# The mixers' output projection as seven block products per pair of tiles, part of them ahead of the last cached page's values

## The edit

Output tiles are taken in pairs. The weights of a pair form a 2 by 2 grid of blocks (512 input features by 128 output features) and the tokens two halves of 160; seven products of blocks (28 matmuls of 160 columns) replace eight. VectorE makes four sums of weight blocks for each pair (`out_sums`, 128x512 each) and four sums of token blocks (`out_tokens`, 128x640 each), some of them inside the page loop's last steps, and combines the products into `x` in ops of 160 columns. Products 1, 2 and 5 of a pair share a bank (`out_early`); seven of those nine for pairs 0 to 2 run in the tail in place of the prompt's tiles, and two in `mixed_out`. `squares` of this norm are woven into the same functions. The values' weights are no longer padded: the two heads of a bank write output partitions 0 to 63 and 64 to 127.

```diff
-    s += [("wuv", 0, 1024)] + [("wo", i, 1024) for i in range(KD)] + [("wq", i, 1024) for i in range(2)]
+    s += [("wuv", 0, 512)] + [("wo", i, 1024) for i in range(KD)] + [("wq", i, 1024) for i in range(2)]
...
+OUT_SUMS = [(0, 0), (1, 0), (2, 0)] + [(q, k) for q in range(3) for k in (1, 3, 2)] + [(3, k) for k in (0, 1, 3, 2)]
...
+        out_w = [[view(3072 + 2048 * i + 512 * n, 512, "p (k c) -> p k c", k=4) for n in range(4)] for i in range(2)]
+        out_w0 = view(7168, 512, "p (k c) -> p k c", k=4)
+        out_t = [v.rearrange("p (k t) -> p k t", k=4) for v in
+                 [view(8042, 640)] + [view(M + 6912 + 640 * n, 640) for n in range(3)]]
+        out_q = [[mix[:, 4 - 4 * f:8 - 4 * f, HALF * t:HALF * t + HALF] for t in range(2)] for f in range(2)]
+        out_e_t = [view(M + 8832 + 480 * i, 480) for i in range(3)]
+        out_e = [v.rearrange("p (a t) -> p a t", a=3) for v in out_e_t]
+        out_p6 = [view(M + 10272 + HALF * i, HALF) for i in range(2)]
+        out_p67 = [view(M + 10592 + HALF * i, HALF) for i in range(2)]
...
+            if which == 1:
+                return banks.emptied("o4", l, m // 2) if m % 2 else on["out_even"].at(l, m // 2 + 1)
+            return banks.emptied("mwo", l, m)
...
-                    if t == NB * GROUPS + 2:
+                    if t % 4 == 1 and 0 <= t // 4 - 2:
+                        cache_values(l, t // 4 - 2)
+                    if t == NB * GROUPS + 1:
                         pe.wait_ge(*on["mix_ssd"].at(l))
                         pe.wait_ge(*on["mix_gla"].at(l))
-                        mixed_out_prompt(l, 0)
-                    if t in (NB * GROUPS + 5, NB * GROUPS + 6):
-                        mixed_out_prompt(l, t - NB * GROUPS - 4)
-                    if t == NB * GROUPS + 1:
+                        out_early(l, 0, 1)
                         cache_max(l, NB - 1)
+                        for j in range(4):
+                            pe.wait_ge(*banks.emptied("ov", l, j))
+                        out_early(l, 0, 2)
+                    if t % 4 == 2 and 0 <= t // 4 - 2:
+                        cache_fold(l, t // 4 - 2)
                     if t % 4 == 2 and 0 <= t // 4 - 1 < NB:
                         cache_max_rows(l, t // 4 - 1)
-                    if t % 4 == 1 and 0 <= t // 4 - 2:
-                        cache_values(l, t // 4 - 2)
-                    if t % 4 == 2 and 0 <= t // 4 - 2:
-                        cache_fold(l, t // 4 - 2)
+                    if t == NB * GROUPS + 2:
+                        out_early(l, 0, 5)
+                        out_early(l, 1, 1)
+                        out_early(l, 1, 2)
+                    if t == NB * GROUPS + 5:
+                        out_early(l, 1, 5)
+                    if t == NB * GROUPS + 6:
+                        out_early(l, 2, 1)
...
-                    mm(b[:, 0:TP], early["wuv"][:, 2 * j, :], olat[:, 2 * j, 0:TP], start=True, stop=False)
-                    mm(b[:, 0:TP], early["wuv"][:, 2 * j + 1, :], olat[:, 2 * j + 1, 0:TP], start=False,
-                       stop=True).then_inc(banks.full("ov", l, j), 1)
-            def mixed_out_prompt(l, m):
...
+                    for hh in range(2):
+                        last = mm(b[64 * hh:64 * hh + 64, 0:TP], early["wuv"][:, 2 * j + hh, :], olat[:, 2 * j + hh, 0:TP], **F)
+                    last.then_inc(banks.full("ov", l, j), 1)
+            def out_early(l, q, p):
+                if p == 1:
+                    banks.open("early", "oe", l, q)
+                    pe.wait_ge(*banks.before("oe", l, q))
+                    early["u"] = slot("wo", 2 * q, "o7", l, q).rearrange("p (k c) -> p k c", k=KD)
+                    early["v", q] = slot("wo", 2 * q + 1, "o4", l, q).rearrange("p (k c) -> p k c", k=KD)
+                if p == 5:
+                    pe.wait_ge(*on["out_tokens"].at(l, 1))
+                    pe.wait_ge(*on["out_sum"].at(l, OUT_SUMS.index((q, 0)) + 1))
+                at, held, moving = {1: (0, early["u"][:, 4:8, :], out_q[0][0]), 5: (1, out_sum(q, 0), out_t[0]),
+                                    2: (2, early["u"][:, 0:4, :], out_q[1][0])}[p]
+                out = banks.of("oe", l, q)[:, HALF * at:HALF * at + HALF]
+                for k in range(4):
+                    last = mm(out, held[:, k, :], moving[:, k, :], start=(k == 0), stop=(k == 3))
+                if p == 5:
+                    last.then_inc(banks.full("oe", l, q), 1)
+            def out_late(l, q):
+                def product(p, held, moving, sums, tokens):
+                    name = f"o{p}"
+                    out = banks.open("out", name, l, q)
+                    pe.wait_ge(*banks.before(name, l, q))
+                    if sums is not None:
+                        pe.wait_ge(*on["out_sum"].at(l, OUT_SUMS.index((q, sums)) + 1))
+                    if tokens and q == 0:
+                        pe.wait_ge(*on["out_tokens"].at(l, tokens))
+                    for k in range(4):
+                        last = mm(out[:, 0:HALF], held[:, k, :], moving[:, k, :], start=(k == 0), stop=(k == 3))
+                    last.then_inc(banks.full(name, l, q), 1)
+                product(3, out_sum(q, 3), out_q[1][1], 3, 0)
+                product(6, out_sum(q, 1), out_t[1], 1, 2)
+                product(7, out_sum(q, 2), out_t[2], 2, 3)
+                product(4, early["v", q][:, 0:4, :], out_t[3], None, 4)
             def mixed_out(l):
-                first_half(l, 3)
                 pe.wait_ge(*banks.emptied("po", l, NB - 1))
-                b = banks.open("mix", "ov_new", l)
+                b = banks.open("late", "ov_new", l)
                 pe.wait_ge(*banks.before("ov_new", l))
                 for j in range(4):
-                    mm(b[:, j * TS:(j + 1) * TS], early["wuv"][:, 2 * j, :], olat[:, 2 * j, TP:T], start=True, stop=False)
-                    last = mm(b[:, j * TS:(j + 1) * TS], early["wuv"][:, 2 * j + 1, :], olat[:, 2 * j + 1, TP:T],
-                              start=False, stop=True)
+                    for hh in range(2):
+                        last = mm(b[64 * hh:64 * hh + 64, j * TS:(j + 1) * TS], early["wuv"][:, 2 * j + hh, :],
+                                  olat[:, 2 * j + hh, TP:T], **F)
                 last.then_inc(banks.full("ov_new", l), 1)
-                first_half(l, 4)
-                for m in (0, 3, 1, 4, 2, 5, 6, 7):
...
-            def first_half(l, m):
...
+                out_early(l, 2, 2)
+                out_early(l, 2, 5)
+                pe.wait_ge(*banks.emptied("ov_new", l))
+                for q in range(OUT_PAIRS):
+                    if q == 3:
+                        for p in (1, 2, 5):
+                            out_early(l, q, p)
+                    out_late(l, q)
...
+                    if t == NB * GROUPS - 4:
+                        out_tokens(l, 0)
+                        dve.wait_ge(stored, 16 * (STORES * l + STORES - 1))
+                    if NB * GROUPS - 4 < t < NB * GROUPS:
+                        out_sums(l, t - NB * GROUPS + 3, (0,))
+                    if t == NB * GROUPS + 1:
+                        out_sums(l, 0, (1,))
+                    if t == NB * GROUPS + 2:
+                        out_sums(l, 0, (3,))
+                    if t == NB * GROUPS + 3:
+                        out_sums(l, 0, (2,))
+                        out_sums(l, 1, (1, 3, 2))
+                        out_early(l, 0)
+                out_early(l, 1)
+            def out_tokens(l, n):
+                (t00, t01), (t10, t11) = out_q
+                a, b = ((t01, t00), (t11, out_t[0]), (t11, t01), (t10, out_t[1]))[n]
+                if n in (1, 3):
+                    dve.wait_ge(on["out_tokens"].sem, on["out_tokens"].n)
+                TTO(out_t[n], a, b, ALU.subtract).then_inc(V.fire(on["out_tokens"]), 1)
+            def out_sums(l, q, which):
+                u, u_here = slot_of(l, "wo", 2 * q)
+                v, v_here = slot_of(l, "wo", 2 * q + 1)
+                u, v = [w[:, :].rearrange("p (k c) -> p k c", k=KD) for w in (u, v)]
+                (u0, u1), (v0, v1) = [(w[:, 4:8, :], w[:, 0:4, :]) for w in (u, v)]
+                if which[0] == 0:
+                    dve.wait_ge(*u_here)
+                    dve.wait_ge(*v_here)
+                if q >= 2 and which[0] == (1, 0)[q - 2]:
+                    dve.wait_ge(*banks.filled("o7", l, q - 2))
+                for k in which:
+                    assert on["out_sum"].n % len(OUT_SUMS) == OUT_SUMS.index((q, k))
+                    a, b, op = ((v0, v1, ALU.add), (out_sum(q, 0), u0, ALU.subtract), (u0, v0, ALU.subtract),
+                                (u1, out_sum(q, 1), ALU.subtract))[k]
+                    if k in (1, 3):
+                        dve.wait_ge(*on["out_sum"].at(l, OUT_SUMS.index((q, k // 2)) + 1))
+                    TTO(out_sum(q, k), a, b, op).then_inc(V.fire(on["out_sum"]), 1)
...
+            def halves(q):
```

(96 more changed lines are left out.)

## What the kernel has to compute

```python
def mla_values(o_lat, w_uv):                 # o_lat: (tokens, 8 heads, 128), w_uv: (128, 8, 64)
    return jnp.einsum('blhc,chv->blhv', o_lat, w_uv)          # 512 features
def trunk_layer(x, ...):
    ...
    # o_mla (512) from the prompt's attention and, for the new tokens, from attention over
    # 16 cached pages of 128 tokens for each of 8 samples; o_ssd (256), o_gla (256)
    x = x + jnp.concatenate([o_mla, o_ssd, o_gla], axis=-1) @ lp['w_o']     # 1024 x 1024
    x = x + mem_attend(rms_norm(x, lp['norm_mem']), mem_k, mem_v, lp)
    ...
```

## Where the time went without the edit

| | before |
|---|---|
| three timed runs, median (lowest to highest) | 1399.95 us (1396.43 to 1403.69) |
| profiled execution's span | 1397.4 us |
| TensorE matmul busy | 1364.9 us (98%) |
| TensorE weight loads busy | 1121.3 us (80%) |
| VectorE busy | 893.7 us (64%) |
| ScalarE busy | 593.9 us (43%) |
| granted TensorE clock around layer 0's tail (340 to 425 us) | 1.00 |

### One profiled run, no edit

The page is one execution under the profiler, slowest core; times in us unless marked ns, Lnnn a source line. Parts: engine busy times, 40 slices in busy tenths (PEclk is TensorE's granted clock), DMA queues, the critical chain, the costliest instruction groups (busy, mean ns, idle before and its releaser), DMA issues.

```text
span 1397.4 us, 23342 instructions
## 1 busy us (share of the span) xinstructions
PE 1364.9 (98%) x8160; PEld 1121.3 (80%) x8160; DVE 893.7 (64%) x1850; ACT 593.9 (43%) x1607; POOL 205.9 (15%) x330
## 2 busy tenths in 40 slices
PE   9999899999998999999999999999999999999999
PEld 6676757777776999999976677677777669999999
DVE  1337558888425878797423574688883358788963
ACT  2166657767325233320012765577762343333200
POOL 1001122211012122220000101212100121222200
PEclk9999999999999999999999997999999999999999
DMA  7332434443044334344433323344430353443442
GB/s 263 124 105 78 165 102 131 123 113 106 1 158 178 134 124 151 126 145 136 148 129 121 107 85 131 119 130 116 119 85 30 136 187 133 140 140 133 140 135 87
DMA packets 79718, 175.24 MB, mean 125 GB/s; under 512 B 11793, under 2 KB 46130, under 8 KB 78706
## 3 DMA queue, kind: packets, MB, share of 16 engines
q1 hardware_dynamic: 75952, 164.11, 35.9%
q0 software_dynamic: 3360, 9.18, 2.1%
q10 hardware_dynamic: 290, 0.45, 0.1%
HBM read 167.42 MB, written 6.29 MB: 124 GB/s over the span
## 4 chain that ended last, share of the span: by engine, by line
PE 62%; DVE 24%; ACT 9%; issue 3%; DMA 1%; SPq 1%; DVEq 0%
PE pair L517 13%; PE pair L887 8%; DVE area L1695 8%; PE pair L888 8%; PE pair L1169 8%; ACT area L1891 4%; PE pair L1004 3%; PE bank L1169 3%; PE bank L923 2%; DVE area L1713 2%; DVE area L1719 2%; PE pair L894 2%; ACT area L1897 2%; PE pair L979 2%; DVE area L1711 2%
## 5 line engine op out<-in xcount | busy, mean ns | idle before, releaser
L517 PE MATMUL pair<-xg,slot 128*128 128x320 f32 x768 | 213.9, 436 | 2.0 <-DMA slot<-in_weights 1.9
L517 PEld LDWEIGHTS pair<-xg,slot 128*128 128x128 f32 x768 | 145.7, 191 | 65.8 <-issue 4.6
L1564 DVE TENSOR_REDUCE small<-sq 128x8 f32<-128x512 f32 x256 | 168.0, 681 | 46.7 <-ACT sq L2130 45.5
L2130 ACT ACTIVATE sq<-pair 128x512 f32<-128x512 f32 x256 | 152.3, 595 | 5.8 <-DVE small L1564 5.8
L1695 DVE TENSOR_TENSOR area<-slot 128x512 f32<-128x512 f32 (+1 forms) x128 | 85.4, 668 | 42.7 <-PE pair L1169 42.7
L1138 PE MATMUL pair<-sq,area 128*128 128x160 f32 x736 | 112.1, 301 | 0.1
L887 PE MATMUL pair<-wkq,area 128*128 128x288 f32 x320 | 107.6, 418 | 0.0
L1138 PEld LDWEIGHTS pair<-sq,area 128*128 128x128 f32 x736 | 102.8, 190 | 1.9 <-DVE area L1695 1.2
L888 PE MATMUL pair<-wkq,area 128*128 128x288 f32 x320 | 103.8, 406 | 0.0
L1891 ACT ACTIVATE area<-area 128x336 f32<-128x336 f32 (+6 forms) x114 | 62.1, 549 | 94.4 <-DVE area L1713 79.9
L2335 POOL DMA_INDIRECT krT<-in_cache_r,kr_rows x64 | 61.1, 954 | 223.4 <-PE pair L894 220.4
(11 more groups left out here) (462 smaller groups left out, 2685.7 us busy)
## 6 DMA issues: line engine op xcount, KB each, us to landing
slot<-in_weights SPq DMA_DIRECT2D x216, 512.0 KB, 3.7
area<-in_cache SPq DMA_DIRECT2D x160, 130.0 KB, 2.1
kept<-in_cache SPq DMA_DIRECT2D x96, 130.0 KB, 2.2
slot<-in_weights SPq DMA_DIRECT2D x18, 384.0 KB, 3.4
xg<-in_ssd_t SPq DMA_DIRECT2D x2, 1024.0 KB, 4.7
area<-in_ssd_n SPq DMA_DIRECT2D x2, 1024.0 KB, 11.1
hs_out<-area POOLq DMA_DIRECT2D x2, 1024.0 KB, 4.2
x<-in_x SPq DMA_DIRECT2D x4, 320.0 KB, 6.1
```

Source lines behind the costliest of these rows:

```text
L517: last = mm(out[:, 0:T], w[:, k, :], xg[:, k, :], start=(k == 0), stop=(k == KD - 1))
L1564: dve.tensor_reduce(ssk[:, t % 2, 8 * j:8 * j + 8], ksq[k % 3], AX.X, ALU.add).then_inc(V.fire(on["k_summed"]), 1)
L2130: f(ksq[k % 3].rearrange("p (a h) d -> p a h d", a=2), b4[:, :, :, NQ - at:NQ - at + 64], ACT.Square).then_inc(A.fire(on["key_free"]), 1)
```

## A guess before measuring

TensorE was taken to bound the kernel where the change acts. After the maximum, 5.8 us less work minus 1.5 and 1.5 us of losses gave 2.8 us a layer, 5.6 us in two: 1394.5 us, between 1388 and 1400 us.

## Measured

The kernel now needs 1.1% less time.

The changed kernel takes 1385.42 us (median of 4 runs, 1383.62 to 1387.00) against 1399.64 us before (4 runs): ratio 0.9894, 95% interval 0.9867 to 0.9922, 14.2 us less. The profiled execution's span fell from 1397.4 to 1381.8 us. TensorE's matmuls are busy 1349.6 us (1364.9 before), VectorE 938.2 us (893.7 before).

A forecast was written before the change was run, and what follows sets the result against it.

The forecast's parts named there:

- What bounds the kernel: Pages' last stretch, and last sample's maximum to projection's end: TensorE always busy, except 1.42 us waiting for VectorE.
- one gap of 1.42 us: Before the transpose of the last sample's maximum: TensorE waits 1.42 us for VectorE, its only idle time there.
- The work taken from TensorE: Projection and values' products: about 6.4 us less a layer, the projection falling from about 37.8 to 34.1 us.
- The side-by-side products: Values' products, half-width: two run at once, prompt's 3.6 us become about 1.8 us, new tokens' save perhaps 0.9 us.
- Their 1.8 us only widens the gap: Ahead of the last maximum, set by VectorE: the values' saved 1.8 us becomes waiting; product 1 (1.2 us) moves in.
- Perhaps 1.5 us of new waits: After the maximum: TensorE loses perhaps 1.5 us to VectorE's sums, its small adds and the tail's shorter fillers.
- The feared other side: Through the projection: TensorE waits for VectorE's sums and 160-column adds, 5 us a layer; kernel takes 1404 us.
- the later maximum: Before the last maximum: VectorE gets about 2.9 us more work, so the maximum comes some 1.5 us later.

## Looking back

### Why the prediction was wrong: a price read with its drain in it, and waits that did not come

**The main cause of the measured 14.2 us.** TensorE bounds the stretch from the last cached page to the end of the output projection, and the change took 9.6 us from it in each of two layers (56.30 to 46.71 us), with nothing lost to waits: TensorE's idle time up to the next projection went from 2.51 to 2.30 us. The 9.6 us were taken apart by runs of kernels between the two. With the values' products side by side and sample 6's values ahead of the maximum, but eight block products, the stretch was 53.20 us: 3.1 us for the two small parts. With the early tiles cut at token 160 instead of 256 on top of that it was 50.5 us: 2.7 us for matmuls of 64 columns that are no longer made. The remaining 3.8 us belong to the seven products in place of eight: the projection's matmuls, start to start, took 35.3 us with eight and 31.4 us with seven. The page loop gave 2.0 us a layer back, so 2 x (9.6 - 2.0) = 15.2 us should be gained; 15.6 us came in the two profiled executions, 14.2 us between the medians of the timed runs and 15.3 to 16.6 us between timed runs at the same mean clock.

**What bounds the kernel: right, with one gap left out.** The forecast said that TensorE is the limit, with one gap of 1.42 us in front of the last maximum. There is a second one, 1.09 us of waiting for ScalarE between the last page's rope scores and the values, which it left out; it is 1.09 us after the change too. After the change no product of the projection behind the new tokens' values waits for another engine.

**The work taken from TensorE: right in kind, too small in size.** The forecast had 6.4 us a layer, and 9.1 us went (start to start, 6.4 us from the projection and 2.7 us from the values' products). The old projection's 37.8 us stand (three prompt tiles of 3.6 us, two halves of 2.2 us, 22.6 us). The new one was put at 34.1 us, 0.305 us for a matmul of 160 columns, and takes 31.4 us: a product of four matmuls starts 1.10 us after the one before it, 0.274 us for each matmul. The 0.305 us were the MLP's busy time divided by its count. Busy time counts a group of eight records up to the end of its last one, 299 ns after it started, though the next group starts within that time, so the drain is counted with each group. The kernel's timeline before had the right price, in the MLP's products, start to start (467.34 to 468.43 to 469.51 us):

```profile
467.34 1.25 PE L1138 MATMUL bank<-olat,slot 128*128 128x160 f32 x8
468.43 1.25 PE L1138 MATMUL pair<-sq,area 128*128 128x160 f32 x8
469.51 1.25 PE L1138 MATMUL pair<-sq,slot 128*128 128x160 f32 x8
```

8 records take 1.09 us start to start and 1.25 us of busy time; 0.305 us a matmul is 1.22 us for the four. The drain is the difference. The price of the old work had been read from start to start, so only the new side was too dear, by 2.7 us a layer. The Trainium skill warns, for judging how close a kernel is to its limit, that the matmul busy share is not a good measure, because pipelined instructions look smaller in the trace (Perfetto Trace Analysis, "Identifying the Most-Contended Engine"). Busy time misled here too, but the other way: it made each group look larger, 1.25 us for 1.09 us.

**The side-by-side products: right.** The forecast expected the values' products of two heads, half the array's width each, to run at the same time. It put the prompt's at 3.6 us down to 1.8 us, the new tokens' at 0.9 us less. Measured: 3.56 to 1.99 us of issue (and 0.68 us of waiting for a bank), and 1.73 to 0.62 us.

**"Their 1.8 us only widens the gap": wrong.** The forecast held that what the prompt's values save stays ahead of the last maximum, as waiting for VectorE. It read that the first block product of the first pair moves in front of the maximum, but not that the changed order of the page loop also moves a sample's values there, 2.1 us of work. With those put back behind the maximum alone, TensorE waited 1.60 us and the stretch took 2.1 us more. VectorE did make the maximum later, but by 0.6 us and not by 1.5 us: counted from the start of the last page's rope scores (356.07 us before, 363.00 us after), its reduction ends after 6.66 us in the kernel before and after 7.30 us in the changed one. The rows, first before and then after:

```profile
360.74 1.99 DVE L1585 TENSOR_REDUCE small<-xg 128x64 f32<-128x1088 f32 x1
368.27 2.03 DVE L1627 TENSOR_REDUCE small<-xg 128x64 f32<-128x1088 f32 x1
```

One weight sum of 0.69 us now stands among VectorE's operations that lead to it. TensorE had work until then: the maximum came at 370.30 us, and the transpose followed the block product at 370.51 us with no idle time between.

**"Perhaps 1.5 us of new waits": wrong.** The forecast took 1.5 us off for TensorE waiting behind the maximum, for VectorE's sums and small adds and for shorter fillers. No wait for VectorE shows, and none behind a shorter filler; the new idle time is 0.68 us in the values, ahead of the maximum, where a bank is waited for that ScalarE empties, and 0.53 us, with no releaser shown, ahead of the next projection. What the 0.53 us are was not found. VectorE's busy time in the stretch rose from 17.0 to 37.5 us, but of 46.7 us. The feared other side, 5 us of waits a layer, did not show.

Net, the forecast was 2.8 us a layer in the tail and got 9.6 us: 2.7 us from the price of a product, 0.3 us from the side-by-side products and small rest, and 3.8 us from losses that did not occur (1.5 us for the later maximum, 1.5 us for the new waits, 0.6 us of the values' saving that was to be lost in the gap, and 0.2 us by which idle time fell).

**A cost that the forecast did not have at all.** Once a sample, between two cached pages, the change puts the matmuls that fold a sample's values (128 rows of the array) ahead of the matmul that spreads the maxima (64 rows); before, that one had stood next to the 64-row rope scores. TensorE then changes between 64 and 128 rows four times instead of twice, and a sample takes 21.18 us instead of 20.84 us, 0.34 us in each of six samples, 2.0 us a layer. With the old order alone put back in the changed kernel a sample took 20.84 us; with the changed order, but that matmul widened to 128 rows, 20.90 us. The Trainium skill states the rule (TensorEngine Tiling (Array Packing), "Key Properties"): changing the tiling mode drains TensorE. The traces agree that a change costs time, with 0.34 us for two changes more.

### What to carry to other kernels

Price a stream of matmuls from start to start inside a long run of the same form, never as busy time over count, and price both sides of a comparison in the same way. When a tile must be computed in two parts, try the cut in the middle: for the eight weight blocks of a tile, 160 and 160 columns come to 4.4 us by the measured steps and 256 and 64 to 5.4 us, and for three tiles the cut was worth 2.7 us. Compare timed runs at the same granted clock where it is recorded. When small matmuls are reordered for latency, keep those that use the same rows of the array side by side, and read every moved line of the diff as work that may fill or open a gap.

### What the runs showed of the hardware that was not expected

- A change between matmuls of 64 and of 128 rows costs 0.14 to 0.17 us (two more in each sample cost 0.34 us; with two of them taken out by widening a matmul, 0.28 us came back), though both products are tiny and nothing waits. It shows as longer steps between starts and never as idle time.
- A record of 64 columns with 128x128 float32 weights takes 0.11 us and one of 160 columns 0.137 us (256: 0.222 us): a quarter of 256 columns costs half of their time. The Trainium skill's sentence that the spacing of a stream is set by weight loads and matmuls both (TensorE: Matmul & The Clock Gate, "Back-to-back issue gap") agrees: ahead of the 64-column products two weight loads start every 0.22 us, as often as the products do, and in the changed kernel the weight loads are busy 40.9 of the tail's 46.7 us.
- Products of 256 columns whose outputs go to partitions 0 to 63 and 64 to 127 run side by side: 12 records take 1.51 us from the first start to the last end, 0.13 us each, against 0.22 us for a full-width record.
- The granted clock moves the total as much as the change does. The profiled execution of the kernel with eight block products, the values' products side by side and sample 6's values ahead of the maximum had a mean clock of 1.000 and took 1378.5 us, less than the changed kernel's 1381.8 us at 0.989, though its tails are 6.5 us longer each; its runs from 0.985 to 1.000 took 1397.9 to 1380.3 us. In runs of the kernel before, 0.009 of mean clock was worth 11.5 us.
- The clock falls while TensorE is busy, too. In the kernel before, it stood at 0.50 (the 1.2 GHz level) from 170 to 180 us, after TensorE had been busy 7.80 and then 9.76 of 10 us; in the kernel at 1.000 it had been busy 8.38 and 9.38 of 10 us at the same place. What sets it off was not found; stretches cut at landmarks and runs at the same mean clock were what compared these kernels.
